# Shifted rows through a DRAM copy, and a reordered start, in the convolution stage of a decode-step kernel

## The diff under test

The 16 shifted copies of each chunk, from SBUF to SBUF and spread over ScalarE and GpSimd (in the last chunk SyncE too), become one store of `u_p[:, m]` to a DRAM tensor `u_rows` and four loads from it, one for each shift, all issued by GpSimd. SyncE no longer waits for the tokens before it issues weights; the sample history is loaded after four units instead of two. The first input product runs its products with `w_hi` first and those with `w_lo` after. Vectors and taps are turned after the first input product, the taps are stacked after the second, the history is turned after the third. In the last chunk the split of a later unit comes after the gate and the gated rows. The copy of the old sample state, and the zero fills of `rows_in` and `rows_out`, are issued later.

```diff
-    def shift_rows(engine, m, shifts, ready):
+    def shift_rows(engine, m):
 
         engine.wait_ge(group_free, m + 1)
+        engine.dma_start(u_rows[m], u_p[:, m, :]).then_inc(u_out, 16)
         if m >= 2:
             engine.wait_ge(tap_w_used, m - 1)
-        for s in shifts:
-            for g in range(SHIFTS):
-                n = min(U4, U4_READ - s)
-                engine.dma_start(u4[m % 2][GROUP * s:GROUP * s + GROUP, g, 0:n], u_p[GROUP * g:GROUP * g + GROUP, m, s:s + n]
-                                 ).then_inc(ready[m % 2], 16)
+        engine.wait_ge(u_out, 16 * (m + 1))
+        if m == 0:
+            engine.wait_ge(taps_turned, 1)
+        if m == 1:
+            engine.wait_ge(hist_turned, DC // 2)
+        for s in range(SHIFTS):
+            n = min(U4, U4_READ - s)
+            engine.dma_start(u4[m % 2][GROUP * s:GROUP * s + GROUP, :, 0:n],
+                             u_rows[m, :, s:s + n].rearrange("(g c) n -> c g n", g=SHIFTS)).then_inc(u4_ready[m % 2], 16)
...
# SyncE
-        sp.wait_ge(x_ld, 5 * 16)
-        load(0)
-        load(1)
+        for u in range(4):
+            load(u)
...
-        for u in range(2, U_GU):
+        for u in range(4, U_GU):
             load(u)
-        shift_rows(sp, DC - 1, (0,), u4_ready)
...
# GpSimd
         for m in range(DC):
-            shift_rows(pool, m, (2, 3) if m < DC - 1 else (2,), u4_more)
+            shift_rows(pool, m)
...
         pool.wait_ge(zrow_made, 1)
+        pool.wait_ge(tap_w_used, DC)
...
# ScalarE
-        act.dma_start(new_conv_s[0, :, 0:HIST - DEC_T], state_conv[0, :, DEC_T:HIST]).then_inc(stores, 16)
...
-        act.wait_ge(vec_ready, 1)
         for m in range(8):
-            split(U_CIN + m + AHEAD)
+            if m < DC - 1:
+                split(U_CIN + m + AHEAD)
+            if m == 0:
+                act.wait_ge(vec_ready, 1)
             act.wait_ge(unit_used, U_CIN + m + 1)
...
-            shift_rows(act, m, (0, 1) if m < DC - 1 else (1, 3), u4_ready)
+            if m == DC - 1:
+                split(U_CIN + m + AHEAD)
...
# VectorE
         for m in range(8):
-            split(U_CIN + m + AHEAD)
+            if m < DC - 1:
+                split(U_CIN + m + AHEAD)
...
             v.wait_ge(group_free, m + 1)
+            if m == DC - 1:
+                split(U_CIN + m + AHEAD)
+            if m == 1:
+                v.wait_ge(taps_turned, 2)
+                V.tensor_copy(w4[:].rearrange("p g c k -> p (g c k)"), ps[:, 5, 0:SHIFTS * DC * TAP_STEPS]).then_inc(taps_ready, 1)
+                v.wait_ge(taps_ready, 2)
+            if m == 2:
+                copy_history()
+            if m >= 1:
+                stack_taps(m - 1)
             if m >= 2:
                 add_taps(m - 2)
-            every = [P, SHIFTS, TAP_STEPS, GROUP]
-            V.tensor_tensor(tap_w[:, m % 2], ident4[:].unsqueeze(1).unsqueeze(1).broadcast_to(every),
-                            w4[:, :, m].unsqueeze(3).broadcast_to(every), ALU.mult).then_inc(tap_w_ready, 1)
+        stack_taps(DC - 1)
...
# TensorE
+        def first_linear():
+
+            hi, lo = pairs(w_hi[:, 0]), pairs(w_lo[:, 0])
+            pe.wait_ge(hi_done, 1)
+            for k in range(DC):
+                pe.wait_ge(xpose_free, k + 1)
+                for o in range(2):
+                    for x in X:
+                        nc.tensor.matmul(ps[:, o, 0:T], hi(k, o), x(k), start=k == 0 and x is X[0], stop=False, skip_group_check=True)
+            pe.wait_ge(lo_done, 1)
+            for k in range(DC):
+                for o in range(2):
+                    m = nc.tensor.matmul(ps[:, o, 0:T], lo(k, o), X[0](k), start=False, stop=k == DC - 1, skip_group_check=True)
+            m.then_inc(unit_used, 1)
...
         for m_ in range(8):
+            if m_ == 0:
+                first_linear()
+                turn_vectors()
+            else:
+                linear(U_CIN + m_, G_CIN + m_, 8, pairs, *X)
             if m_ == 1:
-                pe.wait_ge(vec_ready, 1)
-                pe.wait_ge(taps_ready, 1)
+                stack_rows()
             if m_ == 2:
-                pe.wait_ge(hist_copied, 2)
-            linear(U_CIN + m_, G_CIN + m_, 8, pairs, *X, arrive=m_ == 0)
-            if m_ == 0:
                 turn_history()
             if m_ >= 2:
                 taps(m_ - 2)
```

More of the change, by code:

```diff
@@ L440, in build @@
     rows_in = nc.dram_tensor("rows_in", [(MAX_JOBS + 1) * SLOTS, D], F32, kind="Internal").ap()
+    u_rows = nc.dram_tensor("u_rows", [DC, P, U4_READ], F32, kind="Internal").ap()
     rows_out = nc.dram_tensor("rows_out", [(MAX_JOBS + 1) * SLOTS, D], F32, kind="Internal").ap()
@@ L503, in build @@
     u4_ready = [sem(f"u4_ready{b}") for b in range(2)]
-    u4_more = [sem(f"u4_more{b}") for b in range(2)]
+    u_out = sem("u_out")
     tap_w_ready = sem("tap_w_ready")
@@ L1090, in _ @@
             if i == 1:
+                act.dma_start(new_conv_s[0, :, 0:HIST - DEC_T], state_conv[0, :, DEC_T:HIST]).then_inc(stores, 16)
                 act.wait_ge(edge_copied, 1)
@@ L1438, in _ @@
             last.then_inc(xpose_free, 1)
+        V.tensor_copy(idle_w[:], ident[:])
+        split(0)
+        split(1)
+        v.wait_ge(vec_turned, 1)
+        V.tensor_copy(vec[:], ps[:, 6, 0:VEC_ROWS]).then_inc(vec_ready, 1)
         v.wait_ge(taps_turned, 1)
         V.memset(w_dw[:, :, TAPS], 0.0)
-        V.tensor_copy(w_dw[:, :, 0:TAPS], ps[:, 3, 0:DC * TAPS].rearrange("p (c t) -> p c t", c=DC)
+        V.tensor_copy(w_dw[:, :, 0:TAPS], ps[:, 4, 0:DC * TAPS].rearrange("p (c t) -> p c t", c=DC)
@@ L1442, in _ @@
                       ).then_inc(taps_ready, 1)
[L1443 to L1448, removed]
-        mark(V.reduce_sum(ident4[:], ident[:].rearrange("p (s c) -> p c s", s=SHIFTS), AX))
[L1450 to L1461, removed]
+        mark(V.reduce_sum(ident4[:], ident[:].rearrange("p (s c) -> p c s", s=SHIFTS), AX))
+        mark(V.memset(u4[0][P - GROUP:P, :, U4 - 1:U4], 0.0))
+        def copy_history():
+            for q in range(DC // 2):
+                v.wait_ge(hist_turned, q + 1)
+                V.tensor_copy(u_s[:, 2 * q:2 * q + 2, :, 0:HIST],
+                              ps[:, 4 + q, 0:2 * DEC_B * HIST].rearrange("p (c s t) -> p c s t", c=2, s=DEC_B)
+                              ).then_inc(hist_copied, 1)
+            mark(V.memset(u4[1][P - GROUP:P, :, U4 - 1:U4], 0.0))
+            v.wait_ge(hist_copied, DC // 2)
+            settle()
@@ L1463, in add_taps, with stack_taps @@
+        def stack_taps(m):
+            every = [P, SHIFTS, TAP_STEPS, GROUP]
+            V.tensor_tensor(tap_w[:, m % 2], ident4[:].unsqueeze(1).unsqueeze(1).broadcast_to(every),
+                            w4[:, :, m].unsqueeze(3).broadcast_to(every), ALU.mult).then_inc(tap_w_ready, 1)
         def add_taps(m):
@@ L1481, in _ @@
         for m in range(8):
-            split(U_CIN + m + AHEAD)
+            if m < DC - 1:
+                split(U_CIN + m + AHEAD)
+            if m == 0:
+                v.wait_ge(vec_ready, 1)
+                v.wait_ge(taps_ready, 1)
+                v.wait_ge(consts_made, 8)
+                settle()
             v.wait_ge(gate_ready, m + 1)
@@ L2190, in _, with turn_vectors @@
-        m.then_inc(taps_turned, 1)
-        warm(4)
-        pe.wait_ge(taps_ready, 2)
+        warm(6)
+        def turn_vectors():
+            pe.wait_ge(vec_ld, 8 * 16)
+            nc.tensor.transpose(ps[:, 6, 0:VEC_ROWS], vrow[0:VEC_ROWS], ident[0:VEC_ROWS, 0:VEC_ROWS]).then_inc(vec_turned, 1)
+            pe.wait_ge(tap_ld, 16)
+            for c in range(DC):
+                m = nc.tensor.transpose(ps[:, 4, TAPS * c:TAPS * c + TAPS], tap_rows[:, P * c:P * c + P], ident[0:TAPS, 0:TAPS])
+            m.then_inc(taps_turned, 1)
@@ new lines, in stack_rows @@
+        def stack_rows():
+            pe.wait_ge(taps_ready, 1)
+            for s in range(SHIFTS):
+                for g in range(SHIFTS):
+                    m = nc.tensor.matmul(ps[GROUP * s:GROUP * s + GROUP, 5, DC * TAP_STEPS * g:DC * TAP_STEPS * g + DC * TAP_STEPS],
+                                         ident[:, GROUP * g:GROUP * g + GROUP], w_dw[:, :, s:PE_TAPS:SHIFTS], start=True, stop=True,
+                                         skip_group_check=True)
+            m.then_inc(taps_turned, 1)
@@ L2204, in turn_history @@
         def turn_history():
+            pe.wait_ge(vec_ready, 1)
+            pe.wait_ge(taps_ready, 2)
             pe.wait_ge(hist_ld, 32)
@@ L2221, in taps @@
             pe.wait_ge(tap_w_ready, m + 1)
-            last_part = SHIFTS if m == DC - 1 else 0
-            pe.wait_ge(u4_ready[m % 2], 16 * (2 * SHIFTS * (m // 2 + 1) + last_part))
-            pe.wait_ge(u4_more[m % 2], 16 * (2 * SHIFTS * (m // 2 + 1) - last_part))
+            pe.wait_ge(u4_ready[m % 2], 16 * SHIFTS * (m // 2 + 1))
             for k in range(TAP_STEPS):
```

## What the kernel has to compute

```python
def conv_mixer(x, past, w_in, b_in, w_dw, b_dw, g_ln, b_ln, w_out):
    h = x @ w_in + b_in
    u = h[..., :D_CONV] * jax.nn.sigmoid(h[..., D_CONV:])
    if past is None:
        buf = jnp.pad(u, ((0, 0), (CONV_WIDTH - 1, 0), (0, 0)))
    else:
        buf = jnp.concatenate([past.astype(u.dtype), u], axis=1)
    conv = lax.conv_general_dilated(buf, w_dw[:, None, :].astype(u.dtype), ...,
                                    feature_group_count=D_CONV) + b_dw
    y = jax.nn.silu(layer_norm(conv, g_ln, b_ln)) @ w_out
    return y, buf[:, -(CONV_WIDTH - 1):, :]
```

## Where the time went without the edit

| | us |
|---|---|
| three runs | 1725.39, 1722.24, 1722.65 |
| median | 1722.65 |
| the profiled execution's own time | 1724.23 |
| its span | 1722.6 |

### Its profile

How to read it: one execution, slowest core, us unless ns; L and a number is a source line. 1 busy time by engine, 2 the same in 40 slices (tenths; PEclk the granted TensorE clock), 3 DMA queues, 4 the chain that set the end, 5 groups by cost and what they waited for, 6 DMA issues and landing times.

```text
span 1722.6 us, 27537 instructions
## 1 busy us (share of the span) xinstructions
PE 1605.6 (93%) x10670; PEld 1218.0 (71%) x10670; DVE 998.8 (58%) x1233; ACT 750.4 (44%) x829; POOL 147.4 (9%) x267
## 2 busy tenths in 40 slices
PE   8879999999998999999898989787899999999897
PEld 6758899998965666855344526454688888888685
DVE  4568755447636554573213313231688888888797
ACT  3225543225434223242212312221677777777575
POOL 1350000000031541020000000000000000000300
PEclk9989999999989999989999999888999999999999
DMA  8759454443240541059999999999999999999992
GB/s 237 204 160 312 123 163 148 135 144 115 98 138 23 150 125 42 2 189 363 403 401 404 404 406 396 404 403 388 410 408 371 395 378 364 399 367 370 392 366 112
DMA packets 235517, 465.61 MB, mean 270 GB/s; under 512 B 26613, under 2 KB 125204, under 8 KB 235393
## 3 DMA queue, kind: packets, MB, share of 16 engines
q1 hardware_dynamic: 217438, 426.96, 68.0%
q0 software_dynamic: 11744, 27.78, 5.0%
q10 hardware_dynamic: 6227, 9.40, 1.7%
HBM read 440.86 MB, written 18.76 MB: 267 GB/s over the span
## 4 chain that ended last, share of the span: by engine, by line
PE 72%; DMA 9%; DVE 7%; ACT 5%; ACTq 3%; issue 2%; SPq 1%; POOL 0%; POOLq 0%; DVEq 0%
PE ps L2677 10%; PE ps L2833 8%; PE ps L2834 8%; PE ps L2835 8%; PE ps L2136 6%; PE ps L2138 6%; PE ps L2137 6%; DMA raw<-in_moe_w_gu 5%; PE ps L2670 3%; ACTq L777 2%; PE ps L2671 2%; PE ps L2672 2%; DMA raw<-in_moe_w_down 2%; PE ps L2519 2%; PE ps L2482 2%
## 5 line engine op out<-in xcount | busy, mean ns | idle before, releaser
L1987 DVE TENSOR_TENSOR w_lo<-raw,w_hi 128x2048 fp32r<-128x2048 f32 x168 | 383.2, 2291 | 59.9 <-ACT w_hi L1294 58.9
L1294 ACT ACTIVATE w_hi<-raw 128x2048 fp32r<-128x2048 f32 x168 | 322.3, 1919 | 132.4 <-PE ps L2835 114.6
L1993 DVE TENSOR_TENSOR w_lo<-raw,w_hi 128x2048 fp32r<-128x2048 f32 x42 | 96.3, 2292 | 229.6 <-ACT w_hi L1301 229.6
L2136 PE MATMUL ps<-x_hi,w_hi 128*128 128x304 f32 x672 | 207.8, 309 | 3.1 <-DVE x_lo L1539 1.6
L2138 PE MATMUL ps<-x_lo,w_hi 128*128 128x304 f32 x672 | 202.8, 302 | 0.0
L2137 PE MATMUL ps<-x_hi,w_lo 128*128 128x304 f32 x672 | 202.0, 301 | 0.0
L1429 DVE TENSOR_TENSOR w_lo<-raw,w_hi 128x2048 fp32r<-128x2048 f32 (+4 forms) x129 | 135.6, 1098 | 96.4 <-ACT w_hi L1039 96.3
L2833 PE MATMUL ps<-w_hi,g_hi 128*128 128x512 f32 x448 | 177.5, 396 | 12.6 <-DVE w_lo L1987 12.6
L1039 ACT ACTIVATE w_hi<-raw 128x2048 fp32r<-128x2048 f32 (+4 forms) x129 | 115.5, 949 | 142.0 <-PE ps L2138 65.9
L2835 PE MATMUL ps<-w_hi,g_lo 128*128 128x512 f32 x448 | 175.7, 392 | 0.0
L2834 PE MATMUL ps<-w_lo,g_hi 128*128 128x512 f32 x448 | 175.6, 392 | 0.0
(11 more groups left out here) (464 smaller groups left out, 2507.2 us busy)
## 6 DMA issues: line engine op xcount, KB each, us to landing
raw<-in_moe_w_gu SPq DMA_DIRECT2D x224, 1024.0 KB, 9.8
raw<-in_moe_w_down SPq DMA_DIRECT2D x112, 1024.0 KB, 10.0
raw<-in_ffn_w_gu SPq DMA_DIRECT2D x44, 512.0 KB, 5.1
raw<-in_conv_w_in SPq DMA_DIRECT2D x16, 512.0 KB, 9.5
raw<-in_ffn_w_down SPq DMA_DIRECT2D x16, 512.0 KB, 4.0
kvn<-in_cache_ckv POOLq DMA_DIRECT2D x64, 128.0 KB, 3.4
kvn<-in_cache_ckv SPq DMA_DIRECT2D x64, 128.0 KB, 2.6
rows_in<-zrow POOLq DMA_DIRECT2D x13, 512.0 KB, 13.0
```

The source lines that it names most:

```text
L1294: nc.scalar.activation(w_hi[:, u % SPLIT], raw[:, u % RAW], ACT.Copy).then_inc(hi_done, 1)
L1987: V.tensor_tensor(w_lo[:, u % SPLIT], raw[:, u % RAW], w_hi[:, u % SPLIT].bitcast(F32), ALU.subtract).then_inc(lo_done, 1)
L1993: V.tensor_tensor(w_lo[:, n % F_SPLIT], first_raw(k), w_hi[:, n % F_SPLIT].bitcast(F32), ALU.subtract).then_inc(lo_done, 1)
L2136: nc.tensor.matmul(out, hi, xh, start=start, stop=False, skip_group_check=True)
```

## On the chip

About level: a run takes 0.43% less time than it did.

| | before | after |
|---|---|---|
| median of 17 runs each, us | 1723.03 | 1714.93 |
| lowest to highest, us | 1718.57 to 1727.28 | 1711.11 to 1721.10 |
| span of the profiled execution, us | 1722.6 | 1709.4 |

The ratio after to before is 0.9957, 95% interval 0.9946 to 0.9967: 7.4 us less (0.0043 of 1723.03; the two medians themselves are 8.1 apart), less than half of the 16.8 forecast and outside the range. The profiled execution after is the fastest of its 17, so that its trace shows more gain than the median.

What follows compares the result with a forecast made beforehand. TensorE was taken to bound the stretch touched, apart from three gaps: 5.5 us gained at the start, 2.8 at the first tap product and 8.5 at the last sum to 16.8, giving 1706 us, range 1701 to 1713.

Steps and rivals of the forecast that it cites:

- The first product at 16 us, 5.5 us sooner: Kernel start: with weights issued alongside the tokens, the first input product waits only for token copies and one upper copy.
- 2.8 us at the first tap product: First tap product: 6.8 us of waiting and slow running saved, less 4 us charged for turning vectors, taps and history.
- The middle unchanged at 51.6 us: From the first tap product's end to the last input product's end, TensorE works back to back and stays at 51.6 us.
- 8.5 us at the end of the stage: Last tap product: shifted rows ready 10 us after the last input product, done at 14 to 15 instead of 23.1.
- Nothing later depends on absolute time: After the stage: the 16.8 us gained carries through to the end, and the postponed zero fills have slack.
- The rival that was named: Weights delay tokens, first product near 32 us; store and loads keep the last wait: about 1730 us; slower given 0.03.

## Review

### Why the prediction missed

The main cause of the measured gain is that the two halves of the change work together. With the store and four loads alone the kernel took 1725.06 us (ratio to before 1.0008, 0.9996 to 1.0021); with all the rest and the old sixteen copies 1733.93 (1.0052, 1.0035 to 1.0070); with both 1714.93 (0.9957, 0.9946 to 0.9967). The traces show how. The store and loads alone shorten the tail, the time from the last input product to the norm's sums, from 28.5 us to 25.2; but their way through DRAM takes 15 to 17 us for the first chunk, and the first tap product comes 5.1 us later. In the new order the gated rows come at 30 us instead of 37, which takes this loss back. And with the old copies the new order does not pay, since ScalarE's queue then holds the copies, with 5 us of issuing per chunk and their waits, ahead of the next upper copy. The new order was not taken apart further: what the earlier weights, the order of the first products and the later zero fills give each stays open.

- **The first product at 16 us, 5.5 us sooner: wrong, 2.3.** The prediction had the early weights in time and only the token copies to wait for. The upper copy began at 17.38 us, as before (17.29), and the product at 19.34. Weight unit 0, the first 1 MB, lands in 32 parts; 30 were in by 11.9 us, the others at 15.4 and 17.4. The trace before has the same two late parts, at 15.7 and 17.3 us, with 30 in by 13.6. The 31 rows of the taps, 4 KB each, went one after another until 14.3 us. The Trainium skill, "DMA: Bandwidth & Descriptors", section "Why a DMA increments its semaphore by 16 and not by 1", says that a load from the sync or scalar queue is spread over the largest number of engines up to 16 that divides its row count, and gives 127 partitions as going to one engine; the one-by-one packets of 31 rows agree. With taps and vectors loaded behind unit 0, it landed at 11.4. The product then started at 18.16, because six dummy products take 5.4 us, which the prediction had not counted at all.
- **2.8 us at the first tap product: 2.5 in the trace, by luck** (4.8 at its end, less 2.3). The prediction took the wait for shifted rows to be gone. In this trace they landed at 46.1 us, just as the product began; in two further profiles of the same code up to there it waited 3.1 and 3.5 us and began at 48.9 and 52.0. There nothing is gained at this point: counted in the same way, 0.6 and 1.1 us are lost.
- **The middle unchanged at 51.6 us: right, 51.8** (from 50.2 to 102.0).
- **8.5 us at the end of the stage: wrong, 5.7.** The term that was mis-sized is the landing of the four loads, put at "some 3 us". The store landed in 2.3 us, about as forecast; the last load, issued at 108.25 us, landed at 115.42, 7.2 us later, beside a weight unit whose load was issued at 106.9. So the last rows were ready 13.4 us after the last input product instead of 10, and the last tap product began at 13.6. With VectorE's lower copy of unit 9, whose end releases this weight load, put behind the stacking of the taps, the last load landed in 3.3 us, the tap product began 9.7 us after the input product, and the kernel took 1711.43 us (ratio to before 0.9918, 0.9899 to 0.9936). Of the 5.7 us only 3.6 are an earlier start of the last tap product; 2.0 are its length, 3.88 us instead of 5.92, at a granted clock of 1.00 against 0.64. The other wait there, 2.33 us for stacked taps, cost nothing at the end, for the rows came later still.
- **"Nothing later depends on absolute time": not contradicted.** Of 10.3 us at the norm 9.0 are left at the ranking of the experts. Between those points the profiles range from 611.6 to 619.7 us, so that this 1.3 is no finding.
- **10.3 in the traces, 7.4 in the times.** The traced execution has the best opening of the three with that code: the last input product ended at 102.0, 106.1 and 108.8 us, on average 1.0 sooner than before. It has the best tail too: the three profiles with that code at the end show 22.8, 23.3 and 25.0 us, on average 4.8 less than before. That makes 5.8 together, an estimate from few profiles and one of the kernel before, somewhat under the measured 7.4. What share each point has in the median stays open.

The rival that was named, tokens crowded out by the weights until 32 us, did not occur; the tokens were waited for until 8.5 us. Its other half, that the store and loads keep the last wait, came in part: those rows were ready 3.4 us later than forecast.

### What to carry to other kernels

A copy through DRAM is not a fixed price: ask what else the DMA queues hold when it is issued, and which of your own signals releases that traffic. Before moving a load earlier, see in the trace which parts of it land last and what lies ahead of them. Test the halves of a change apart: here each alone gains nothing or loses, so that the gain belongs to neither. And read a point in several profiles before calling a step right: the one trace here showed a gain at the first tap product that two others did not.

### What the runs showed of the hardware

- A load of 31 rows issued by ScalarE went through one engine and kept 124 KB there until 14.3 us; issued by GpSimd at 11.70, it had landed in 16 parts by 17.7, and the 1 MB units beside it came in evenly.
- The same store of 151 KB took 2.3 us from issue to landing in the quiet tail and 5.6 to 6.0 for the first chunk; the four loads behind it took 9.1 to 10.8 us from the first issue to the last landing under the weight stream (DMA share 1.1 to 1.2) and 5.1 without it.
- TensorE's clock fell to half (granted 0.50) in one profile after a wait of 1.99 us for the tokens, and not in the others after 0.4 to 1.83 us. There the transposes of the tokens took 6.74 us instead of 4.53 and the six dummy products 7.53 instead of 5.42, and the first input product started at 23.15 us instead of 19.34. The dummy products behind the gap did not prevent it.
- The length of a wait does not tell the clock behind it: after the same 2.33 us of waiting for stacked taps the same tap product took 5.56 us in the changed kernel (granted 0.70) and 3.87 in the one with the taps loaded late (1.00).
